# Taking 116 products on constant ones out of TensorE's pauses in a two-block transformer kernel

**Profile.** The page is one execution under the profiler, slowest core; times in us unless marked ns, Lnnn a source line. Parts: engine busy times, 40 slices in busy tenths (PEclk is TensorE's granted clock), DMA queues, the critical chain, the costliest instruction groups (busy, mean ns, idle before and its releaser), DMA issues. The chain is left out here.

```text
span 1669.0 us, 25234 instructions
## 1 busy us (share of the span) xinstructions
PE 1643.1 (98%) x10282; PEld 1306.8 (78%) x10282; DVE 856.6 (51%) x1420; ACT 651.0 (39%) x920; POOL 172.7 (10%) x242
## 2 busy tenths in 40 slices
PE   9999999999999999999999999999999999999997
PEld 7888879999798887999988976566658887566664
DVE  6566564444646556544456867222217785532223
ACT  5465444333445454433435463111114464211111
POOL 2020001111102100111111040000002023000000
PEclk9999999999999999999999999999999999999999
DMA  8544545553654455455556635999996636699996
GB/s 321 181 145 147 181 152 180 194 181 126 227 178 150 152 167 176 163 189 188 169 164 195 191 133 223 419 421 421 420 393 216 192 130 238 247 419 420 420 420 257
DMA packets 153987, 396.73 MB, mean 238 GB/s; under 512 B 20240, under 2 KB 84752, under 8 KB 131344
## 3 DMA queue, kind: packets, MB, share of 16 engines
q1 hardware_dynamic: 153872, 395.18, 64.7%
HBM read 394.10 MB, written 1.05 MB: 237 GB/s over the span
## 5 line engine op out<-in xcount | busy, mean ns | idle before, releaser
L959 PE MATMUL ps<-split,split 128*128 128x256 f32 (+3 forms) x1872 | 632.1, 338 | 0.6 <-issue 0.3
L963 PE MATMUL ps<-split,split 128*128 128x256 f32 (+3 forms) x1872 | 628.2, 336 | 0.6 <-DVE split L2736 0.6
L960 PE MATMUL ps<-split,split 128*128 128x256 f32 (+3 forms) x1872 | 624.1, 333 | 0.0
L937 DVE TENSOR_TENSOR split<-ring,split 128x2048 fp32r<-128x2048 f32 x136 | 312.6, 2305 | 254.0 <-ACT split L930 254.0
L963 PEld LDWEIGHTS ps<-split,split 128*128 128x128 f32 x1872 | 352.3, 188 | 36.2 <-DVE split L2441 1.0
L959 PEld LDWEIGHTS ps<-split,split 128*128 128x128 f32 x1872 | 352.1, 188 | 35.2 <-issue 2.4
L960 PEld LDWEIGHTS ps<-split,split 128*128 128x128 f32 x1872 | 353.5, 189 | 33.1 <-issue 0.5
L930 ACT ACTIVATE split<-ring 128x2048 fp32r<-128x2048 f32 x136 | 260.3, 1915 | 278.1 <-PE ps L963 268.3
L3097 DVE SCALAR_TENSOR_TENSOR arena<-arena,ps 128x256 f32<-128x256 f32 x32 | 15.4, 481 | 169.2 <-ACT arena L2356 133.2
L1887 PE MATMUL ps<-ring,arena 128*64 128x256 f32 x896 | 99.1, 379 | 0.0
L952 DVE TENSOR_TENSOR split<-ring,split 128x1536 fp32r<-128x1536 f32 (+3 forms) x44 | 80.7, 1841 | 34.5 <-ACT split L946 34.2
(11 more groups left out here) (266 smaller groups left out, 1695.2 us busy)
## 6 DMA issues: line engine op xcount, KB each, us to landing
ring<-in_w_in SPq DMA_DIRECT2D x52, 1024.0 KB, 5.1
ring<-in_w_gate_up SPq DMA_DIRECT2D x44, 1024.0 KB, 5.2
ring<-in_expert_w_down SPq DMA_DIRECT2D x32, 1024.0 KB, 12.3
ring<-in_expert_w_gate SPq DMA_DIRECT2D x28, 1024.0 KB, 13.2
ring<-in_expert_w_up SPq DMA_DIRECT2D x28, 1024.0 KB, 14.7
high<-in_expert_w_gate SPq DMA_DIRECT2D x28, 1024.0 KB, 13.9
arena<-in_expert_w_up SPq DMA_DIRECT2D x28, 1024.0 KB, 15.4
ring<-in_w_down SPq DMA_DIRECT2D x22, 1024.0 KB, 4.9
```

Of the source, the lines that this page charges most:

```text
L937: nc.vector.tensor_tensor(split(slot), slot, split(high[:, n % HIGH, :]), ALU.subtract).then_inc(low_done.sem, 1)
L959: nc.tensor.matmul(acc, sh, mh, start=start, stop=False)
L960: nc.tensor.matmul(acc, *second, start=False, stop=False)
L963: return nc.tensor.matmul(acc, *third, start=False, stop=stop)
```

**Starting point.**

| | us |
|---|---|
| median of 3 runs | 1670.52 (1669.82 to 1671.48) |
| profiled execution, its own time | 1670.79 |
| its span, first to last instruction | 1669.0 |
| TensorE busy in the span | 1643.1 |
| VectorE busy | 856.6 |
| ScalarE busy | 651.0 |
| mean granted TensorE clock | 0.995 |

**Computes.**

```python
def first_block(x, ...):            # DEPTH = 2
    h = x
    for layer in range(DEPTH):
        hn = _rmsnorm(h, norm_mix[layer])
        h = h + _mixer(hn, ...)     # retention and stick-breaking attention, gated, then w_out
        hn = _rmsnorm(h, norm_ffn[layer])
        h = h + _swiglu(hn, w_gate_up[layer], w_down[layer])
    return _rmsnorm(h, norm_final)

def second_block(x, ...):           # DEPTH = 2
    for l in range(DEPTH):
        mix = hybrid_mixer(x, ...)  # three kinds of attention, then w_o
        x = layer_norm(DEEPNORM_ALPHA * x + mix, ln1_g[l], ln1_b[l])
        moe = hier_moe(x, ...)      # 4 groups of 8 experts, the 2 best of the best group
        x = layer_norm(DEEPNORM_ALPHA * x + moe, ln2_g[l], ln2_b[l])
    return x
```

**Patch.** 24 of the 140 products on ones stay: those at the start of the program (20 before the first transposes and 4 behind them). The other 116 go, with nothing put in their place; no wait, load or other instruction is moved. By place: between the halves of the merged transposes (3, in both layers of the first block), before `turn_norm("nT2")` (6, in both), at the start of layer 1 (6), between the blocks (10), and in the second block before `turn_z` (16, in both layers), behind the router (8 and 4, in both), before the first gather (4, in both), and before the branch of `more_passes` (18, in layer 0 alone).

```diff
             for l in range(LAYERS):
-                keep_running(bank_of(("gu", 2 * PAIRS - 1)), 20 if l == 0 else 6)
+                if l == 0:
+                    keep_running(bank_of(("gu", 2 * PAIRS - 1)), 20)
                 if l == 0:
                     pe.wait_ge(ident_in, 16)
...
-                    if t == 0:
-                        keep_running(bank_of(("sb", 0)), 3)
                 output_product("wo", "w_out", (T8, T8low), 4, l, mT_dve, 1, high_ready=mT_act)
-                keep_running(bank_of(("mT", 3)), 6)
                 turn_norm("nT2", l, 2)
...
-            keep_running(bank_of(("gu", 2 * PAIRS - 1)), 10)
             for l in range(LAYERS):
                 project_rows(l)
...
                 output_unit(3, l)
-                keep_running(bank2(("xT2", 3)), 16)
                 turn_z(l)
...
                 fill(mm, ("router", 0))
 
-                keep_running(bank2(("ranks", 0)), 8)
                 pe.wait_ge(hot_done.sem, hot_done.at(l, 1))
-                keep_running(bank2(("ranks", 0)), 4)
                 pe.wait_ge(chosen_done.sem, chosen_done.at(l, 1))
...
                     if first:
-                        keep_running(bank2(("sc", 0, 3)), 4)
                         pe.wait_ge(split_low.sem, split_low.at(l, TT))
...
                 def more_passes(done):
 
-                    if l < LAYERS - 1:
-                        keep_running(bank2(("yg", 0, 0, 0)), 18)
                     with pe.If(passes > done):
```

**Estimate beforehand.** TensorE was taken to bound the kernel, except in the expert stage, bound by memory traffic whose start TensorE sets. Routers 15.8, shorter pauses 4.8 and change of layer 0.5 summed to 21.1 us slower: 1691.5 us, range 1678 to 1702.

**Outcome.** The kernel now needs 0.92% more time.

The changed kernel takes 1686.36 us (median of 4 runs, 1683.7 to 1687.62) against 1671.0 us for the kernel before on the same chip: a ratio of 1.0092, 95% interval 1.008 to 1.0105, which is 15.4 us slower. Its profiled execution has a span of 1684.5 us. In these profiles the lines of `kernel.py` are up to nine lower behind the removed calls: L1609 is the L1611 of before, L1813 is L1817, L1822 is L1828, L1842 is L1848, L1596 is L1598 and L2006 is L2015.

What follows compares the result with a forecast made beforehand.

Steps and rivals of the forecast that it cites:

- rival of a quick return: Router stretches and short pauses: the clock is back quickly and gathers run at full; 1680.5 us, chance 0.10.
- Taking them out gives no time at the places where they end with the wait: Transposes, layer start, between blocks, routers: the products only fill waits, so removing them gains no time there.
- The two that were in the way: Behind layer 0's router the twelve delay the ranks, gain -1.0 us; at the change of layer 18 precede the branch.
- The branch: 0 for its cover: Change of layer: a shorter branch brings transposes up to 2 us forward, but the projection waits for VectorE: 0.
- Router stretch, 8.4 us per layer: Half clock: transposes 0.5, router 3.3, gathers 3.3, expert products 1.3 us; bounds 2.5 to 11; two layers less 1.0: +15.8.
- Four shorter pauses, 4.8 us: First block and between blocks: the clock falls in somewhat over half, 1.2 us each, +4.8 (0 to 10.8).
- The two pauses of three products: Between the merged transposes' halves in the first block: TensorE empty 0.7 us amid dense work, costing 0.
- The change of layer, 0.5 us: Between the second block's layers: the clock, already low there, falls earlier at no cost and returns as now: +0.5 (0 to 2).
- What TensorE loses behind about 1055 is covered by the memory stream: Expert stage: a fixed length of memory traffic started by TensorE; TensorE's losses behind about 1055 cost nothing.
- The rival that the stage absorbs it: Expert stage: its end is set by memory, so both layers' router loss vanishes; 1676 us, chance 0.07.
- The rival that short pauses are free: Only router stretches and the change of layer lower the clock: 15.8 + 0.5 = 16.3, 1687 us, chance 0.10.
- The rival that transposes count as idleness: All four short pauses lower the clock 6 us each: 10.8, and 0.5 more per router stretch; 1698.5 us, chance 0.06.

Runs made afterwards that it cites:

- b_only: Kernel before without the 18 products on ones ahead of the branch in layer 0: 1669.4 us, ratio 1.0001.
- wait_late: Kernel before plus 20 products on ones per layer ahead of the seventh duo (duo 6) of the experts: 1680.18 us, ratio 1.0059.
- r_only: Kernel before without the 64 products on ones of the two router stretches; the other 52 stay: 1685.25 us, ratio 1.0092.
- s_only: Kernel before without the 34 products on ones of six shorter pauses (3, 3, 6, 6, 6, 10): 1671.79 us, ratio 1.0012.
- pre_only: Changed kernel with the 16 products before the router's transposes put back in both layers: 1682.29 us, ratio 1.0074 to the kernel before.
- thin: Kernel before with the router stretches' 64 products on ones replaced by as many of 36 float32 columns: 1684.13 us, ratio 1.0082.
- post_only: Changed kernel with the 8, 4 and 4 products behind the router put back in both layers: 1679.64 us, ratio 1.0054 to the kernel before.
- keep_router: Changed kernel with all 64 products on ones of the router stretches put back: 1672.79 us, ratio 1.0018 to the kernel before.

**Why the prediction was right, and where it was off.**

The direction, its place and its mechanism were right: the clock falls where the ones are gone, mostly around the routers, and the time lay in the range. The forecast was 1691.5, 5 us above the measured 1686.4. Two of its sums are slightly off: 21.1 on top of 1670.52 is 1691.6, and the rival of a quick return leaves out the 0.5 for the change of layer. Point by point:

- *Taking them out gives no time at the places where they end with the wait.* Right: nothing was won there. The two that were in the way were sized at -1.0 us behind the first router, and that gain is drowned there by the fall. The -1.0 was the price of a fall in the one execution that was profiled, not of the twelve products: in `b_only`, which keeps them, the clock was at full there and the gathers start 1.0 us sooner against the router than in the trace of before.
- *The branch: 0 for its cover.* Right on the cover. Its ground, that 18 products queued ahead lengthened it, was wrong: it lasts 6.0 us without them, and 3.9 with them in `wait_late`, where the memory traffic had ended.
- *Router stretch, 8.4 us per layer.* Right: 7.9 us in layer 0 of `r_only`, which already contains the -1.0, and 8.9 in layer 1. So 15.8 was forecast for both, against 16.8 there and 14.8 in the changed kernel, whose 9.0 and 5.8 differ because the clock came back once within the second router. The terms hold singly where the clock is low: router 3.3 forecast, 3.1 shown (6.88 less 3.76); gathers 3.3 and 3.3 (7.08 less 3.77). The pace of 0.11 us per product went with the clock, as the transposes suggested: at 0.50 it is 0.21. That the loading of weights sets it was the author's guess, and no run separates it. The clock also stayed down over the empty TensorE behind the router, as the sum has it: 0.50 from 1023.1 to 1026.6, with TensorE busy for 0.30 of 3.5 us.
- *Four shorter pauses, 4.8 us.* This is the term that was mis-sized. It measures 2.0 us in `s_only`, 0.8 in the changed kernel's trace and 1.9 on average over five traces. Somewhat under half of the pauses bring a fall, not somewhat over half. Eight of the nine falls last 3.4 us and not up to 6, and cost 0.4 to 1.5 us and not 1.6 to 2.7. The likely reason is that the products in them are not dense, since they wait for VectorE's low parts anyway, so that the loss of 0.45 per microsecond doesn't hold there. The two pauses of three products cost nothing, as forecast: no trace shows a fall near them.
- *The change of layer, 0.5 us.* Right: the changed kernel loses 0.5 there by its trace, and `b_only` shows no difference in time.
- *What TensorE loses behind about 1055 is covered by the memory stream.* Wrong, by `wait_late`. It did no harm to the sum, since the loss lies ahead of that point and counts either way. The rival that the stage absorbs it rested on the same misreading and is refuted with it, but for the 0.2 and 0.9 us of waiting at the end of the stages, which a later TensorE does not have.
- The rival of a quick return came true once in four chances: in layer 1 of the changed kernel the clock is back within the router, whose 32 products take 4.18 us, but it is down again for the gathers (7.09 us). In both layers of `r_only` and in layer 0 it stays down.
- That the time lies as near to the forecast is partly luck. In `r_only` alone, without that return, the routers lose 16.8 us, 1.0 above their term; with it the changed kernel's loss lies below, as do the pauses. Both shift with the execution.
- The rival that short pauses are free gave 1687 and is nearest to the changed kernel's time, but they aren't free: 2.0 us, with an interval of 0.5 to 3.5. The rival that transposes count as idleness is refuted: in the earlier trace rows and in `pre_only` the clock stays up over 16 transposes and the whole router, when 16 products on ones stand ahead of them, and in `thin` it comes back behind transposes.

The falls stand beside pauses of different length: 3.4 us ahead of the transposes in both layers of the changed kernel, 1.4 to 2.1 us in `s_only` (1.94, 1.44 and 2.11 us ahead of the transposes at 432.92, 666.38 and 858.30), and no idle gap at all in `thin`.

**What to carry to other kernels.**

The filler products earned their place where a wait of over 3 us stood beside thin real products (the router's, the gathers'). Without them the clock stayed at 0.50 for up to 27.3 us there (layer 0 of the changed kernel), the 32 router products took 6.88 us instead of 3.76, and the whole 15 us more (`r_only`). In the short pauses amid dense work they were worth 0.1% (`s_only`). So in another kernel the first kind of place is the one to try. Try wide products and not thin ones, and on both sides of the thin stretch: the thin ones gave back next to nothing here (`thin` 1684.13 us, `r_only` 1685.25), one side 3 or 6 us (`pre_only`, `post_only`), both sides some 12 (`keep_router`). And before calling a stage bound by memory because its share is 1.00, look at whether TensorE waits for landings, or put a small delay into it: in `wait_late` two delays of 4.3 us cost 10 us at a share of 1.00.

**What the runs showed of the hardware.**

- In `thin` TensorE was busy in every microsecond from 1007.7 to 1036.2, from 1008.4 to 1033.3 with no product wider than 192 columns, and the clock was at 0.50 from 1012.3 to 1015.7 and from 1019.1 to 1036.2. The first low stretch holds the 16 transposes, and the clock was back at 1.00 behind them. The second lasted through the 32 products of 160 columns (1025.82, 7.09 us) and ended 2.9 us into the 512-column products behind (from 1033.30).
- Router products (36 columns), transposes (128) and gather products (160), each behind a weight load of its own, followed each other at 0.11 us at PEclk 1.00 and at 0.21 to 0.22 us at 0.50: 32 router products 3.76 and 6.88 us, 8 transposes 1.06 and 1.94 us, 32 gather products 3.77 and 7.08 us, in each case with the last one's own 0.3 to 0.4 us included (kernel before and changed kernel; the transposes by the earlier trace rows).
- With all products on ones in place the clock fell in four of sixteen router stretches, for 3.4 or 6.8 us, and in ten of ten where some or all of them were gone or thin. Where it fell differed from one trace to the next.
- The branch of `more_passes` lasted 5.6 to 6.0 us in layer 0 of twelve traces (DMA share 1.05 over it in the kernel before), 3.3 to 3.9 us in layer 1 of all thirteen (0.02 in the kernel before), and 3.9 us in layer 0 of `wait_late` (0.94 over the first 2.0 us, 0.09 behind). With 18 products queued ahead of it and with none it lasted the same in layer 0, 5.98 and 5.99 us (kernel before, `b_only`). A packet of 16 KB of the queue q8, kind "instruction", starts 3.3 to 3.4 us into the branch in the twelve and 0.9 to 1.3 us into it in the others. Whether the branch waits for that packet, and the packet for the traffic, is not shown: no run changed the traffic alone.
